# Deeper rotation of the input, residual and output tiles in the norm and output stages of a Hymba-style decoder trunk

## The chip, the cores and the metric

The kernel runs on one Trainium2 chip, the same program on all 8 cores, each with its own share of the batch and no traffic between them. The metric is the device time of the slowest core, in microseconds (us).

## What is computed

Each core takes one prompt sequence of 2048 rows, with 16 learned meta rows put ahead of it, and 16 decode sequences of 8 rows: 2192 rows (`TT`) of width 1024 (`D`).

```
xn   = rms_norm(h, norm1_w)
proj = xn @ w_in                               # 1024 x 7176
u_a, z_a, q, k, v, o, z_b, i_pre, f_pre = split(proj)
y_a  = pool_branch(u_a) * silu(z_a)            # causal windows 2/4/8/16
y_b  = mlstm(q, k, v, i_pre, f_pre) * sigmoid(o) * silu(z_b)
y    = concat(y_a, y_b) @ w_out                # 2048 x 1024
h    = h + y
out  = rms_norm(h, normf_w)                    # the meta rows are dropped
```

The states of the pooling and mLSTM branches are outputs too.

## The kernel before, in words

The work of a core is a fixed program, written out in order, with these stages one behind another:

1. Norm. The 2192 rows are cut into 18 tiles (`NTILES`) of 128 rows, the last of 16. For tile j the input rows come from HBM on SP's DMA queue (`load_x_tile`), ScalarE squares and sums them (`junk<-arena`), Ln and Exp on ScalarE give the factor (`stt`), VectorE scales the tile to bf16 (the TENSOR_SCALAR `arena<-arena,stt`), TensorE turns it in eight 128x128 transposes (`ps<-ident,arena`), and VectorE multiplies by `norm1_w` into `xnT` (the TENSOR_TENSOR `xnT<-ps,n1w`). The input tile rotates over 3 buffers, the bf16 tile over 2. VectorE's order in the program is: scale j, evict j, scale j + 1, evict j + 1. The memset of the small `stt` tile on GpSimd rotates over 4.
2. Gates, then the pooling branch in four groups, then the mLSTM branch in four heads. The diff touches none of them.
3. Output. `w_out` has been loaded over `xnT`. For each tile `p5_mm` issues 32 matmuls of 128x512 into two PSUM banks; there are four such pairs of banks, so tile j + 4 uses those of tile j. The first four tiles are computed together, a quarter of the 2048-deep sum at a time (4 x 32 = 128 matmuls), then their four epilogues (`p5_epi`) are issued, and from tile 4 on each tile's matmuls are followed by its epilogue. The epilogue of tile j issues the load of a later input tile on SP, adds PSUM and the input tile into `rt` (TENSOR_TENSOR `arena<-ps,arena`, called TT(j) below), gets the factor on ScalarE, writes `ot` (SCALAR_TENSOR_TENSOR `arena<-arena,stt`, STT(j) below), and issues the store of `ot` on SP. Buffers before: 3 input tiles, 2 `rt`, 2 `ot`. The loads of tiles 0 and 1 stand ahead of the matmuls, the load of tile j + 2 (call it x(j + 2)) at the head of epilogue j.

Every tile of a stage lies in one big SBUF area, `arena`, carved anew for each stage. Waits come from a small planner, class `FW`. Each engine's instructions are issued in the program's order; every buffer carries the events of its last writer and of its readers. At the start of a stage `phase_bufs` gives each of the stage's new buffers the list of all events so far as its writers, so that the first instruction that writes a buffer waits for all of them. The events of DMAs are counted by key (`xt0`, `ot1`, ...), and the count that is waited for is taken at the moment when the waiting instruction is put into the program:

```python
def add(ev):
    k, v = ev
    ...
    if isinstance(k, tuple):
        v = self.cnt[k]
    if need.get(k, 0) < v:
        need[k] = v
```

```python
def all_events(self):
    evs = []
    for k, v in self.cnt.items():
        if v > 0 and k != "sp":
            evs.append((k, v))
    return evs
```

A count that an engine has already waited for isn't waited for again. The keys of the input tiles are made in the norm stage, after its own `phase_bufs`, and are in the lists of all later stages. The keys of `ot` are made in the output stage, after its `phase_bufs`. All instructions carry one line, L158, since one helper issues them; they are told apart by tile names.

Of the kernel before, what the change touches and what calls it, by code (L numbers as in the profile page):

```python
# [7 lines left out]
BF16 = mybir.dt.bfloat16  # L8
# [3 lines left out]
D = 1024  # L12
# [171 lines left out]
def build_nc():  # L184
# [36 lines left out]
    with contextlib.ExitStack() as st:  # L221
# [66 lines left out]
        def phase_bufs(names):  # L288
            evs = fw.all_events()
            out = []  # L290
            for n in names:
                b = Buf(n)
                b.w = list(evs)
                B[n] = b
                out.append(b)
            return out

        def psb(bank):
# [17 lines left out]
              reads=[bf("ps5")], writes=[bf("ps5")])  # L316
        fw.op("dve", lambda e: e.tensor_scalar(out=mh4[:], in0=mh4[:], scalar1=0.25, scalar2=None, op0=ALU.mult),
              reads=[bf("mh4")], writes=[bf("mh4")])
# [15 lines left out]
        def load_x_tile(j, xt, xtb, key):  # L334
            c0, n = NTILES[j]
            segs = [(0, 16, meta, 0), (16, TP, xp, 16), (SOFF, TT, xs, SOFF)]
            for (a, b_, src, base) in segs:
                lo = max(c0, a)
                hi = min(c0 + n, b_)
                if lo < hi:  # L340
                    fw.dma("sp", lambda e, lo=lo, hi=hi, src=src, base=base: e.dma_start(
                        out=xt[lo - c0:hi - c0, :], in_=src[lo - base:hi - base, :]), key, writes=[xtb])
# [6 lines left out]
                                                func=AF.Exp, scale=-0.5), reads=[stb], writes=[stb])  # L349

        cv = Carve()
        xts = [cv.get([128, D]) for _ in range(3)]
        xbs = [cv.get([128, D], BF16) for _ in range(2)]
        xtB = phase_bufs(["xt0", "xt1", "xt2"])
        xbB = phase_bufs(["xb0", "xb1"])
        for j in range(18):
            c0, n = NTILES[j]
            xt, xtb = xts[j % 3], xtB[j % 3]
            xb, xbb = xbs[j % 2], xbB[j % 2]
            stile, stb = stt[j % 4], bf(f"stt{j % 4}")  # L360
            load_x_tile(j, xt, xtb, f"xt{j % 3}")
            fw.op("pool", lambda e, stile=stile: e.memset(stile[:], 0.0), writes=[stb])
            fw.op("act", lambda e, xt=xt, n=n, stile=stile: e.activation(out=junk[0:n, :], in_=xt[0:n, :], func=AF.Square,
                                                                        accum_out=stile[0:n, 0:1]),
                  reads=[xtb, stb], writes=[bf("junk"), stb])
            rstd_from_ss(stile, stb, 0, 1, 1.0 / D)
            fw.op("dve", lambda e, xt=xt, xb=xb, n=n, stile=stile: e.tensor_scalar(
                out=xb[0:n, :], in0=xt[0:n, :], scalar1=stile[0:n, 1:2], scalar2=None, op0=ALU.mult),
                reads=[xtb, stb], writes=[xbb])
            bank = 4 + (j % 2)  # L370
            pv = psb(bank).rearrange("p (k t) -> p k t", t=128)
            for k in range(8):
                fw.op("pe", lambda e, k=k, xb=xb, n=n, pv=pv: e.transpose(out=pv[:, k, 0:n], in_=xb[0:n, k * 128:(k + 1) * 128],
                                                                          identity=ident[0:n, 0:n]),
                      reads=[xbb, bf("ident")], writes=[PB[bank]], inc=(k == 7))
            fw.op("dve", lambda e, pv=pv, c0=c0, n=n: e.tensor_tensor(
                out=xnT[:, :, c0:c0 + n], in0=pv[:, :, 0:n], in1=n1w[:, :].unsqueeze(2).to_broadcast([128, 8, n]), op=ALU.mult),
                reads=[PB[bank], bf("n1w")], writes=[bf("xnT")])

        def proj_fm(wt, wb, f0, nf, tb, bank, src=None):  # L380
            c0, n = tb
            for k in range(8):
# [4 lines left out]
        cv = Carve()  # L387
# [11 lines left out]
              reads=[bf("bif")], writes=[bf("nbf")])  # L399
        for ti, tb in enumerate(TBLK):  # L400
# [6 lines left out]
                  reads=[PB[b0], bf("bif")], writes=[bf("G_ig")])  # L407
            fw.op("act", lambda e, b1=b1, c0=c0, n=n: e.activation(out=G_sp[:, c0:c0 + n], in_=ps[0:4, b1, 0:n], func=AF.Exp, scale=-1.0,
                                                                  bias=nbf[:, 0:1]),
                  reads=[PB[b1], bf("nbf")], writes=[bf("G_sp")])  # L410
# [3 lines left out]
              reads=[bf("G_sp")], writes=[bf("G_P")])  # L414
        for j in range(NSEQ):
# [3 lines left out]
                  reads=[bf("G_sp")], writes=[bf("G_P")])  # L419
        fw.op("dve", lambda e: e.tensor_tensor(out=G_gg[:], in0=G_ig[:], in1=G_P[:], op=ALU.add),  # L420
              reads=[bf("G_ig"), bf("G_P")], writes=[bf("G_gg")])
        fw.op("dve", lambda e: e.tensor_tensor_scan(out=G_Mx[:, 0:TP], data0=G_gg[:, 0:TP], data1=G_gg[:, 0:TP], initial=0.0,
                                                    op0=ALU.max, op1=ALU.max),
              reads=[bf("G_gg")], writes=[bf("G_Mx")])
        for j in range(NSEQ):
# [3 lines left out]
                  reads=[bf("G_gg"), bf("m0T")], writes=[bf("G_Mx")])  # L429
# [13 lines left out]
        def qrow(src, kind, row0, escale=1.0):  # L443
# [5 lines left out]
            else:  # L449
# [10 lines left out]
              reads=rdm, writes=[bf("Dall")])  # L460
        fw.op("dve", lambda e: e.tensor_tensor(out=Dall[:, 1:17], in0=G_Mx[:, 15:1936:128], in1=G_Mx[:, 143:TP:128], op=ALU.subtract),
              reads=rdm, writes=[bf("Dall")])
        fw.op("dve", lambda e: e.tensor_tensor(out=Dall[:, 17:33], in0=m0T[:, :], in1=G_Mx[:, SOFF + 7:TT:8], op=ALU.subtract),
              reads=rdm, writes=[bf("Dall")])
        fw.op("act", lambda e: e.activation(out=Dall[:], in_=Dall[:], func=AF.Exp), reads=[bf("Dall")], writes=[bf("Dall")])
        fw.op("dve", lambda e: e.tensor_tensor(out=msm[:, 0:1], in0=G_Mx[:, TP - 1:TP], in1=G_P[:, TP - 1:TP], op=ALU.subtract),
              reads=[bf("G_Mx"), bf("G_P")], writes=[bf("msm")])
        fw.op("dve", lambda e: e.tensor_tensor(out=msm[:, 1:17], in0=G_Mx[:, SOFF + 7:TT:8], in1=G_P[:, SOFF + 7:TT:8], op=ALU.subtract),
              reads=[bf("G_Mx"), bf("G_P")], writes=[bf("msm")])
        fw.dma("sp", lambda e: e.dma_start(out=m_prompt[:, :], in_=msm[:, 0:1]), "smallout", reads=[bf("msm")])  # L470
        fw.dma("sp", lambda e: e.dma_start(out=m_sample.rearrange("j h -> h j"), in_=msm[:, 1:17], **NCD), "smallout", reads=[bf("msm")])
        for ct, (c0, L) in enumerate(CHUNKS):
            bank = 4 + (ct % 2)
            fw.op("pe", lambda e, c0=c0, L=L, bank=bank: e.transpose(out=ps[0:L, bank, 0:96], in_=Qt[:, c0:c0 + L], identity=identf[0:96, 0:96]),
                  reads=[bf("Qt"), bf("cst")], writes=[PB[bank]])
# [3 lines left out]
                  reads=[PB[bank]], writes=[bf("tokQ")])  # L479
        for h in range(4):  # L480
# [3 lines left out]
                  reads=[bf("Dall"), bf("cst")], writes=[PB[bank]])  # L484
            fw.op("act", lambda e, h=h, bank=bank: e.activation(out=dec_bc[:, h, :], in_=ps[:, bank, 0:33], func=AF.Copy),
                  reads=[PB[bank]], writes=[bf("dec_bc")])
        for dc in range(2):
# [3 lines left out]
                  reads=[bf("sn_tok"), bf("cst")], writes=[PB[bank]])  # L491
            fw.op("act", lambda e, dc=dc, bank=bank: e.activation(out=nT_f[:, dc, :], in_=ps[:, bank, 0:64], func=AF.Copy),
                  reads=[PB[bank]], writes=[bf("nT_f")])
        fw.op("dve", lambda e: e.tensor_copy(out=nT_b[:], in_=nT_f[:]), reads=[bf("nT_f")], writes=[bf("nT_b")])

        cv = Carve()
# [137 lines left out]
        cv = Carve()  # L634
# [46 lines left out]
        for h in range(4):  # L681
# [4 lines left out]
            for dc in range(2):  # L686
                for tb in TBLK:
# [4 lines left out]
                          reads=[PB[bank]], writes=[bf("qT")])  # L692
# [3 lines left out]
                          reads=[PB[bank]], writes=[bf("kT")])  # L696
            wv, wvb = load_w(4096 + 256 * h)
            for dc in range(2):
                yb = 8 + 2 * h + dc
                for ti, tb in enumerate(TBLK):  # L700
# [7 lines left out]
                          reads=[PB[bo]], writes=[bf(f"tho{i2}")])  # L708
                    fw.op("act", lambda e: e.activation(out=thz[i2][:, 0:n], in_=ps[:, bz, 0:n], func=AF.Tanh, scale=0.5),
                          reads=[PB[bz]], writes=[bf(f"thz{i2}")])  # L710
                    fw.op("act", lambda e: e.activation(out=zsb[i2][:, 0:n], in_=ps[:, bz, 0:n], func=AF.Copy, scale=mh4[:, 2 * h + dc:2 * h + dc + 1]),
                          reads=[PB[bz], bf("mh4")], writes=[bf(f"zsb{i2}")])
                    fw.op("dve", lambda e: e.scalar_tensor_tensor(out=t1b[i2][:, 0:n], in0=thz[i2][:, 0:n], scalar=1.0,
                                                                  in1=zsb[i2][:, 0:n], op0=ALU.add, op1=ALU.mult),
                          reads=[bf(f"thz{i2}"), bf(f"zsb{i2}")], writes=[bf(f"t1b{i2}")])
                    fw.op("pool", lambda e: e.tensor_tensor(out=tho[i2][:, 0:n], in0=tho[i2][:, 0:n], in1=t1b[i2][:, 0:n], op=ALU.mult),
                          reads=[bf(f"tho{i2}"), bf(f"t1b{i2}")], writes=[bf(f"tho{i2}")])
                    fw.op("pool", lambda e: e.tensor_tensor(out=yT[:, yb, c0:c0 + n], in0=tho[i2][:, 0:n], in1=t1b[i2][:, 0:n], op=ALU.add),
                          reads=[bf(f"tho{i2}"), bf(f"t1b{i2}")], writes=[bf("yT")])
# [13 lines left out]
            if pre_v:  # L733
# [5 lines left out]
                for ct_ in range(NCH):  # L739
                    c0_, L_ = CHUNKS[ct_]  # L740
                    bk_ = nbank()
                    for k in range(8):
                        fw.op("pe", lambda e, k=k: e.matmul(out=ps[0:L_, bk_, 0:256], lhsT=xnT[:, k, c0_:c0_ + L_], rhs=wv[:, k, :],
                                                            start=(k == 0), stop=(k == 7)),
                              reads=[bf("xnT"), wvb], writes=[PB[bk_]], inc=(k == 7))
# [255 lines left out]
        fw.dma("sp", lambda e: e.dma_start(out=n_sample[:, :], in_=nn_tok[:, :]), "smallout", reads=[bf("nn_tok")])  # L1001

        cv = Carve()
        xts = [cv.get([128, D]) for _ in range(3)]
        rts = [cv.get([128, D]) for _ in range(2)]
        ots = [cv.get([128, D]) for _ in range(2)]
        nfw = cv.get([128, D])
        phase_bufs(["nfw"])
        fw.dma("sp", lambda e: e.dma_start(out=nfw[:], in_=normf_w.partition_broadcast(128)), "const", writes=[bf("nfw")])
        xtB = phase_bufs(["xt0", "xt1", "xt2"])  # L1010
        rtB = phase_bufs(["rt0", "rt1"])
        otB = phase_bufs(["ot0", "ot1"])
        def p5_mm(j, qs):
            c0, n = NTILES[j]
            b0 = (j % 4) * 2
# [7 lines left out]

        def p5_epi(j):
            c0, n = NTILES[j]
            xt, xtb = xts[j % 3], xtB[j % 3]
            rt, rtb = rts[j % 2], rtB[j % 2]
            ot, otb = ots[j % 2], otB[j % 2]
            stile, stb = stt[j % 4], bf(f"stt{j % 4}")
            b0 = (j % 4) * 2  # L1030
            if j + 2 < 18:
                load_x_tile(j + 2, xts[(j + 2) % 3], xtB[(j + 2) % 3], f"xt{(j + 2) % 3}")
            fw.op("dve", lambda e: e.tensor_tensor(out=rt[0:n, :].rearrange("p (a b) -> p a b", b=512),
                                                   in0=ps[0:n, b0:b0 + 2, :], in1=xt[0:n, :].rearrange("p (a b) -> p a b", b=512), op=ALU.add),
                  reads=[PB[b0], PB[b0 + 1], xtb], writes=[rtb])
            fw.op("pool", lambda e: e.memset(stile[:], 0.0), writes=[stb])
            fw.op("act", lambda e: e.activation(out=junk[0:n, :], in_=rt[0:n, :], func=AF.Square, accum_out=stile[0:n, 0:1]),
                  reads=[rtb, stb], writes=[bf("junk"), stb])
            rstd_from_ss(stile, stb, 0, 1, 1.0 / D)
            fw.op("dve", lambda e: e.scalar_tensor_tensor(out=ot[0:n, :], in0=rt[0:n, :], scalar=stile[0:n, 1:2],  # L1040
                                                          in1=nfw[0:n, :], op0=ALU.mult, op1=ALU.mult),
                  reads=[rtb, stb, bf("nfw")], writes=[otb])
            for (a_, b_, dst, base) in [(16, TP, y_prompt, 16), (SOFF, TT, y_sample, SOFF)]:
                lo = max(c0, a_)
                hi = min(c0 + n, b_)
                if lo < hi:
                    fw.dma("sp", lambda e, lo=lo, hi=hi, dst=dst, base=base: e.dma_start(out=dst[lo - base:hi - base, :],
                                                                                        in_=ot[lo - c0:hi - c0, :]),
                           f"ot{j % 2}", reads=[otb])

        load_x_tile(0, xts[0], xtB[0], "xt0")
        load_x_tile(1, xts[1], xtB[1], "xt1")
        for q4 in range(4):
            for j in range(4):
                p5_mm(j, [q4])
# [59 lines left out]
```

How the kernel before makes its waits and increments, by code:

```python
            def body(engine):  # L152
                for waits, fn, inc in self.prog[e]:
                    for k, v in waits:
                        engine.wait_ge(self.sem[k], v)
                    if fn is None:
                        continue
                    ins = getattr(engine, fn[0])(*fn[1], **fn[2])
                    if inc is not None:
                        ins.then_inc(self.sem[inc[0]], inc[1])
```

## Time and profile before

| what | value |
|---|---|
| median of 2 runs | 1230.9 us (1228.23 to 1233.56) |
| the profiled execution, its own time | 1231.34 us |
| its span, slowest core (core 7) | 1229.8 us |
| spans of the cores 0 to 7 | 1206.1, 1226.0, 1207.1, 1227.6, 1225.5, 1206.0, 1214.0, 1229.8 us |
| busy share of the span: TensorE, VectorE, ScalarE, GpSimd | 67%, 41%, 37%, 11% |
| TensorE's mean granted clock, core 7 | 0.835 |
| norm stage on core 7 | about 15 to 82 us |
| output stage on core 7 | 1094.85 us to the end |

The span runs from the first to the last instruction of a core; the execution's own time holds 1.5 us more. Busy time counts an engine's own instructions and not its waits.

### The profile page before, as it was taken

Reading aid. Unit: us, or ns where it says so; the run is one execution under the profiler, and the core shown is the slowest. Engines: PE = TensorE matmul, PEld = TensorE weight load, DVE = VectorE, ACT = ScalarE, POOL = GpSimd, SP = SyncE. Lnnn points to the kernel's source line nnn. Section 1 sums busy time; section 2 is a strip of 40 time slices with the busy share of each in tenths; the row PEclk is TensorE's granted clock in tenths of the full one; section 3 lists DMA queues with packets and bytes.
Section 4 is the critical chain, followed back from the end, with each engine's and each line's share of the span. In section 5 each row is a group of like instructions: output and inputs, shape, how many; then the busy total and the mean of one; then the engine's idle time right before and its main releaser. Section 6 shows DMA issues by size and latency. Waiting matters only on the chain.

```text
span 1229.8 us, 16228 instructions; the slowest of 8 cores (1206.0 to 1229.8 us)
## 1 busy us (share of the span) xinstructions
PE 823.4 (67%) x4718; PEld 442.8 (36%) x4718; DVE 507.4 (41%) x1016; ACT 455.6 (37%) x1293; POOL 138.4 (11%) x242
## 2 busy tenths in 40 slices
PE   0252357767475986657986649876469834669997
PEld 0221123323132444533444414454324523424443
DVE  1646217384852024761136730356600115732533
ACT  2531323222120345552456624456514425621322
POOL 0000100000001061010340010700102500000000
PEclk9996579979796997877987969978769965569999
DMA  5510071201004122329103294023391065313752
GB/s 105 169 57 1 14 102 18 35 1 18 18 1 53 24 61 68 96 65 124 18 21 100 87 88 75 1 78 103 49 124 18 1 123 126 94 49 92 230 171 90
DMA packets 82417, 85.14 MB, mean 69 GB/s; under 512 B 9346, under 2 KB 73082, under 8 KB 82314
## 3 DMA queue, kind: packets, MB, share of 16 engines
q1 hardware_dynamic: 49018, 64.69, 18.4%
q0 software_dynamic: 33312, 19.42, 14.0%
q8 instruction: 40, 0.66, 0.2%
q14 instruction: 47, 0.39, 0.2%
HBM read 76.11 MB, written 27.85 MB: 85 GB/s over the span
## 4 chain that ended last, share of the span: by engine, by line
PE 41%; DVE 20%; DMA 13%; issue 11%; ACT 10%; POOL 3%; DVEq 1%; SPq 1%; ACTq 0%; POOLq 0%
PE ps L158 41%; DVE arena L158 15%; DMA wslot<-w_in 6%; ACT arena L158 5%; ACT junk L158 2%; DMA xnT<-w_out 2%; DVE yT L158 2%; DVE stt L158 2%; ACT stt L158 2%; POOL arena L158 2%; DMA arena<-xp 2%; POOL yT L158 1%; DMA arena<-spool 1%; DVEq L155 1%; SPq L158 1%
## 5 line engine op out<-in xcount | busy, mean ns | idle before, releaser
L158 PE MATMUL ps<-xnT,wslot 128*128 128x512 bf16 (+1 forms) x1920 | 389.2, 363 | 32.3 <-DMA wslot<-w_in 31.3
L158 ACT ACTIVATE arena<-ps 128x512 f32<-128x512 f32 (+10 forms) x366 | 163.3, 465 | 431.2 <-PE ps L158 306.8
L158 PEld LDWEIGHTS ps<-xnT,wslot 128*128 128x128 bf16 x1920 | 180.0, 101 | 234.8 <-issue 68.5
L158 PE MATMUL ps<-arena 128*128 128x257 bf16 (+4 forms) x864 | 141.5, 302 | 148.0 <-DVE yT L158 49.1
L158 DVE SCALAR_TENSOR_TENSOR arena<-arena 128x512 f32<-128x512 f32 (+3 forms) x56 | 54.9, 980 | 265.3 <-ACT arena L158 246.5
L158 PEld LDWEIGHTS ps<-arena 128*128 128x128 bf16 (+1 forms) x864 | 84.1, 115 | 195.9 <-issue 178.8
L158 PE MATMUL ps<-xnT,yT 128*128 128x512 bf16 (+1 forms) x576 | 126.9, 383 | 1.3 <-DVE arena L158 1.0
L158 PE MATMUL ps<-ident,arena 128*128 128x128 bf16 (+2 forms) x432 | 63.1, 272 | 93.3 <-DVE arena L158 64.2
L158 DVE SCALAR_TENSOR_TENSOR arena<-arena,dec_bc,ps 128x514 f32<-128x514 f32 (+1 forms) x132 | 97.5, 742 | 0.6 <-PE ps L158 0.6
L158 PE MATMUL ps<-wslot,xnT 128*128 128x256 bf16 (+1 forms) x576 | 89.2, 312 | 6.8 <-ACT arena L158 6.8
L158 DVE TENSOR_TENSOR arena<-arena 128x2448 f32<-128x2448 f32 (+5 forms) x34 | 65.2, 1920 | 57.9 <-ACT arena L158 54.9
L158 ACT ACTIVATE arena<-arena 128x512 bf16<-128x512 f32 (+2 forms) x132 | 73.5, 608 | 31.1 <-DVE arena L158 27.8
L158 PEld LDWEIGHTS ps<-xnT,yT 128*128 128x128 bf16 (+1 forms) x576 | 56.5, 98 | 71.7 <-issue 5.4
L158 ACT ACTIVATE junk<-arena 128x1024 bf16<-128x1024 f32 (+1 forms) x36 | 38.0, 1056 | 117.3 <-DVE arena L158 94.3
L158 PEld LDWEIGHTS ps<-ident,arena 128*128 128x128 bf16 (+2 forms) x432 | 38.3, 118 | 107.1 <-issue 103.6
L158 ACT ACTIVATE stt<-stt 128x1 f32<-128x1 f32 (+1 forms) x180 | 36.5, 203 | 91.5 <-DVE stt L158 81.3
L158 PEld LDWEIGHTS ps<-wslot,xnT 128*128 128x128 bf16 (+1 forms) x576 | 60.0, 110 | 20.7 <-issue 8.4
L158 POOL MEMSET stt<- 128x16 f32 x108 | 11.1, 113 | 474.4 <-DVE arena L158 410.7
L158 DVE TENSOR_SCALAR arena<-ps,stt 128x256 bf16<-128x256 f32 (+1 forms) x72 | 39.1, 543 | 55.6 <-ACT stt L158 55.6
L158 POOL DMA_DIRECT2D wslot<-w_in x28 | 24.9, 898 | 321.8 <-PE ps L158 321.5
L158 ACT ACTIVATE junk<-ps 128x256 bf16<-128x256 f32 (+1 forms) x144 | 55.2, 383 | 13.8 <-ACT junk L158 0.4
L158 PE MATMUL ps<-cst,arena 96*128 96x96 f32 (+4 forms) x50 | 13.4, 326 | 69.3 <-ACT Dall L158 40.0
(66 smaller groups left out, 623.1 us busy)
## 6 DMA issues: line engine op xcount, KB each, us to landing
arena<-sC SPq DMA_DIRECT2D x64, 256.0 KB, 2.9
C_sample<-arena SPq DMA_DIRECT2D x64, 256.0 KB, 2.2
arena<-xp SPq DMA_DIRECT2D x30, 512.0 KB, 4.1
wslot<-w_in POOLq DMA_DIRECT2D x28, 512.0 KB, 13.9
y_prompt<-arena SPq DMA_DIRECT2D x15, 512.0 KB, 3.0
xnT<-w_out POOLq DMA_DIRECT2D x4, 1024.0 KB, 9.4
C_prompt<-arena SPq DMA_DIRECT2D x4, 256.0 KB
arena<-spool SPq DMA_DIRECT2D x2, 480.0 KB, 7.3
```

The source lines that it names most:

```text
L155: engine.wait_ge(self.sem[k], v)
L158: ins = getattr(engine, fn[0])(*fn[1], **fn[2])
```

## The change

The norm stage gets 8 input tiles and 3 bf16 tiles; the output stage gets 6 input tiles, 3 `rt` and 3 `ot`. In the output stage the loads of tiles 0 to 4 stand ahead of the matmuls, and epilogue j issues the load of tile j + 5. No computation is changed.

```diff
@@ norm stage
-        xts = [cv.get([128, D]) for _ in range(3)]
-        xbs = [cv.get([128, D], BF16) for _ in range(2)]
-        xtB = phase_bufs(["xt0", "xt1", "xt2"])
-        xbB = phase_bufs(["xb0", "xb1"])
+        NX1 = 8
+        xts = [cv.get([128, D]) for _ in range(NX1)]
+        xbs = [cv.get([128, D], BF16) for _ in range(3)]
+        xtB = phase_bufs([f"xt{i}" for i in range(NX1)])
+        xbB = phase_bufs(["xb0", "xb1", "xb2"])
...
-            load_x_tile(j, xt, xtb, f"xt{j % 3}")
+            load_x_tile(j, xt, xtb, f"xt{j % NX1}")
@@ output stage
-        xts = [cv.get([128, D]) for _ in range(3)]
-        rts = [cv.get([128, D]) for _ in range(2)]
-        ots = [cv.get([128, D]) for _ in range(2)]
+        NX5 = 6
+        xts = [cv.get([128, D]) for _ in range(NX5)]
+        rts = [cv.get([128, D]) for _ in range(3)]
+        ots = [cv.get([128, D]) for _ in range(3)]
...
-        xtB = phase_bufs(["xt0", "xt1", "xt2"])
-        rtB = phase_bufs(["rt0", "rt1"])
-        otB = phase_bufs(["ot0", "ot1"])
+        xtB = phase_bufs([f"xt{i}" for i in range(NX5)])
+        rtB = phase_bufs(["rt0", "rt1", "rt2"])
+        otB = phase_bufs(["ot0", "ot1", "ot2"])
@@ p5_epi
-            if j + 2 < 18:
-                load_x_tile(j + 2, xts[(j + 2) % 3], xtB[(j + 2) % 3], f"xt{(j + 2) % 3}")
+            jn = j + NX5 - 1
+            if jn < 18:
+                load_x_tile(jn, xts[jn % NX5], xtB[jn % NX5], f"xt{jn % NX5}")
@@ ahead of the matmuls
-        load_x_tile(0, xts[0], xtB[0], "xt0")
-        load_x_tile(1, xts[1], xtB[1], "xt1")
+        for j_ in range(NX5 - 1):
+            load_x_tile(j_, xts[j_], xtB[j_], f"xt{j_}")
```

## Rows read from the trace of the kernel before

**Rows 1.** The page's costliest groups: the matmuls of the output stage (busy, mean ns | idle before).

```profile
L158 PE MATMUL ps<-xnT,yT 128*128 128x512 bf16 (+1 forms) x576 | 126.9, 383 | 1.3 <-DVE arena L158 1.0
```

**Rows 2.** Waits on core 7, 0 to 80 us (us in total, times, longest).

```profile
DVE xnT L158 <- PE ps L158: 22.6, 17, 1.3
ACT junk L158 <- DMA arena<-xp: 18.5, 13, 1.9
...
DVE arena L158 <- ACT stt L158: 11.1, 2, 10.7
```

**Rows 3.** Timeline of core 7, norm stage (start, us, engine, what, [idle before <- releaser]).

```profile
60.76 0.74 DVE L158 TENSOR_SCALAR arena<-arena,stt 128x1024 bf16<-128x1024 f32 x1
...
61.65 1.01 PE L158 MATMUL ps<-ident,arena 128*128 128x128 bf16 x8 [2.21 <-DVE arena L158]
...
62.84 1.23 DVE L158 TENSOR_TENSOR xnT<-ps,n1w 128x1024 bf16<-128x1024 bf16 x1 [1.34 <-PE ps L158]
...
63.98 0.75 DVE L158 TENSOR_SCALAR arena<-arena,stt 128x1024 bf16<-128x1024 f32 x1
...
77.34 0.75 DVE L158 TENSOR_SCALAR arena<-arena,stt 128x1024 bf16<-128x1024 f32 x1 [0.39 <-ACT stt L158]
```

**Rows 4.** The chain that ended last, core 7, start of the norm stage (start, us, what).

```profile
17.15 4.57 DMA arena<-xp
```

**Rows 5.** Core 7, output stage: SP's timeline row of x(0) to x(2), SP's own waits.

```profile
1107.71 8.01 SPq L158 DMA_DIRECT2D arena<-xp  x3
...
SPq L155 <- DMA arena<-xp: 9.4, 3, 3.7
```

**Rows 6.** Timeline of core 7, the first epilogues of the output stage.

```profile
1121.22 1.23 DVE L158 TENSOR_TENSOR arena<-ps,arena 128x1024 f32<-128x1024 f32 x1 [26.66 <-PE ps L158]
...
1124.53 1.28 DVE L158 SCALAR_TENSOR_TENSOR arena<-arena,stt 128x1024 f32<-128x1024 f32 x1 [2.08 <-ACT stt L158]
...
1126.28 0.42 SPq L158 DMA_DIRECT2D arena<-xp  x1
1131.29 1.23 DVE L158 TENSOR_TENSOR arena<-ps,arena 128x1024 f32<-128x1024 f32 x1 [5.47 <-DMA arena<-xp]
1132.66 42.68 PE L158 MATMUL ps<-xnT,yT 128*128 128x512 bf16 x197 [0.97 <-DVE arena L158]
...
1135.80 1.22 DVE L158 TENSOR_TENSOR arena<-ps,arena 128x1024 f32<-128x1024 f32 x1
```

**Rows 7.** The chain of core 0 around its first epilogue.

```profile
1088.06 8.56 DMA arena<-xp
...
1097.74 1.24 DVE arena L158
```

**Rows 8.** Timeline of core 3: x(0) to x(2), TT(0), TT(1), TensorE on tile 5.

```profile
1104.94 8.57 SPq L158 DMA_DIRECT2D arena<-xp  x3
...
1118.14 1.22 DVE L158 TENSOR_TENSOR arena<-ps,arena 128x1024 f32<-128x1024 f32 x1 [26.81 <-PE ps L158]
...
1129.09 1.23 DVE L158 TENSOR_TENSOR arena<-ps,arena 128x1024 f32<-128x1024 f32 x1 [6.36 <-DMA arena<-xp]
...
1130.46 29.73 PE L158 MATMUL ps<-xnT,yT 128*128 128x512 bf16 x137 [1.86 <-DVE arena L158]
```

**Rows 9.** Spans and granted clocks: core 3.

```profile
core 3: 1227.6 us, clock 0.841
```

**Rows 10.** Timelines of cores 0, 2 and 6: TensorE after a stall of the output stage.

```profile
1099.12 7.07 PE L158 MATMUL ps<-xnT,yT 128*128 128x512 bf16 x31 [2.83 <-DVE arena L158]
...
1100.23 8.75 PE L158 MATMUL ps<-xnT,yT 128*128 128x512 bf16 x32 [3.84 <-DVE arena L158]
...
1114.01 11.25 PE L158 MATMUL ps<-xnT,yT 128*128 128x512 bf16 x38 [3.25 <-DVE arena L158]
```

**Rows 11.** Stretches of cores 2 and 6 (busy by engine, then granted clock, DMA share, GB/s).

```profile
1102.23:1104.23 2.00, 2.00 (x6) 0.76 (x5) 1.22 (x1) 0.00 (x0) 0.11 (x1) 0.50 0.00 0
...
1116.00:1118.00 2.00, 2.00 (x6) 0.76 (x5) 2.00 (x2) 0.00 (x0) 0.11 (x1) 0.50 0.00 0
```

More of the change, by code:

```diff
@@ L351, in build_nc @@
         cv = Carve()
-        xts = [cv.get([128, D]) for _ in range(3)]
-        xbs = [cv.get([128, D], BF16) for _ in range(2)]
-        xtB = phase_bufs(["xt0", "xt1", "xt2"])
-        xbB = phase_bufs(["xb0", "xb1"])
+        NX1 = 8
[3 more added lines that the diff above has]
+        xbB = phase_bufs(["xb0", "xb1", "xb2"])
         for j in range(18):
             c0, n = NTILES[j]
-            xt, xtb = xts[j % 3], xtB[j % 3]
-            xb, xbb = xbs[j % 2], xbB[j % 2]
+            xt, xtb = xts[j % NX1], xtB[j % NX1]
+            xb, xbb = xbs[j % 3], xbB[j % 3]
             stile, stb = stt[j % 4], bf(f"stt{j % 4}")
-            load_x_tile(j, xt, xtb, f"xt{j % 3}")
+            load_x_tile(j, xt, xtb, f"xt{j % NX1}")
             fw.op("pool", lambda e, stile=stile: e.memset(stile[:], 0.0), writes=[stb])
@@ L1025, in p5_epi @@
             c0, n = NTILES[j]
-            xt, xtb = xts[j % 3], xtB[j % 3]
-            rt, rtb = rts[j % 2], rtB[j % 2]
-            ot, otb = ots[j % 2], otB[j % 2]
+            xt, xtb = xts[j % NX5], xtB[j % NX5]
+            rt, rtb = rts[j % 3], rtB[j % 3]
+            ot, otb = ots[j % 3], otB[j % 3]
             stile, stb = stt[j % 4], bf(f"stt{j % 4}")
             b0 = (j % 4) * 2
-            if j + 2 < 18:
-                load_x_tile(j + 2, xts[(j + 2) % 3], xtB[(j + 2) % 3], f"xt{(j + 2) % 3}")
+            jn = j + NX5 - 1
+            if jn < 18:
+                load_x_tile(jn, xts[jn % NX5], xtB[jn % NX5], f"xt{jn % NX5}")
             fw.op("dve", lambda e: e.tensor_tensor(out=rt[0:n, :].rearrange("p (a b) -> p a b", b=512),
@@ L1048, in p5_epi @@
                                                                                         in_=ot[lo - c0:hi - c0, :]),
-                           f"ot{j % 2}", reads=[otb])
-        load_x_tile(0, xts[0], xtB[0], "xt0")
-        load_x_tile(1, xts[1], xtB[1], "xt1")
+                           f"ot{j % 3}", reads=[otb])
+        for j_ in range(NX5 - 1):
+            load_x_tile(j_, xts[j_], xtB[j_], f"xt{j_}")
         for q4 in range(4):
```

## The prediction

> **What bounds the kernel now.** The change touches two stages, so I read those two and not the page's shares. First the waits of the norm stage: who is late there? Then its timeline, for one whole period; then the page's row of the output stage's matmuls, to see whether TensorE ever waits; and last the timeline and SP's queue around the first epilogues, since whatever is wrong with a rotation shows while it starts.
>
> The norm stage is not bound by its loads, though ScalarE's waits look so: 13 waits on the input's DMA, 18.5 us [rows 2]. These are ScalarE's spare time. VectorE, in the same stretch, waited on ScalarE twice, one of them the start of the stage: 11.1 less 10.7 leaves 0.4 us. What repeats is VectorE's wait for the transposes, 22.6 us in 17 waits. The timeline shows the loop: scale at 60.76, transposes at 61.65, eviction at 62.84, next scale at 63.98 [rows 3]: 3.22 us for a tile. VectorE works in order and the next scale stands behind this tile's eviction, so the period is scale, transposes, eviction, with no load in it. Only one scale was late, that at 77.34, by 0.39 us: tile 16, whose rows come by two DMAs one behind the other.
>
> The output stage is bound by TensorE: 126.9 us busy, 1.3 us idle [rows 1]. One input tile and one store move in the roughly 7 us that TensorE takes for a tile. A deeper rotation has nothing to hide there but the first epilogues, and those are worth a close look.
>
> **The one stall there.** TT(1) sat idle 5.47 us until an input DMA had landed [rows 6]. Its own input tile had been loaded long before. The DMA that let it go was issued at 1126.28, and by the program that is x(3), which TT(1) doesn't use. The planner's rule says why: TT(1) is the first to write `rt1`, so it waits for every event of the stage's list, and for a DMA key it takes the count at that point of the program. x(3) stands just ahead of TT(1) and has key `xt0`. So a first write to an `rt` buffer waits for every load issued so far, the next tiles' too. x(3) in turn stands in SP's queue behind the store of tile 0, which waits for STT(0). The loop is TT(0), ScalarE, STT(0), store, x(3), landing, TT(1): 1131.29 - 1121.22 = 10.07 us on core 7, 1129.09 - 1118.14 = 10.95 us on core 3 [rows 6, 8]. Without such a wait epilogues follow each other in 1135.80 - 1131.29 = 4.51 us [rows 6]. Core 0 shows the same for TT(0), the first writer of `rt0`: it was let go by x(2), landing 8.56 us after 1088.06, and started at 1097.74, 1.12 us later, the time of the rest of its waits [rows 7].
>
> The rule holds on SP too. x(1) is the first write to its buffer, so it waits until x(0) has landed, and x(2) until x(1) has: SP waited three times, 9.4 us [rows 5]. Three issues took 8.01 us from the first's start to the last's end; less 0.35 us for the last issue, two steps of 3.83 us. On core 3 (8.57 - 0.35)/2 = 4.11 us [rows 8]. TensorE pays only 0.97 us on core 7 and 1.86 us on core 3, before tile 5, which needs the banks that TT(1) empties.
>
> **The change part by part, norm stage.** Five more input tiles take away the 0.4 us before tile 16. The third bf16 tile is worth nothing: the transposes of tile j - 2 are over before scale j. The eight loads at the start go out at once, as three do now, since no key of the input tiles is yet in that stage's list. x(0) now lands after 4.57 us with two loads behind it [rows 4]. With seven behind it I bound the extra by 0 and by 5 x 4.57/3 = 7.6 us (all eight sharing evenly); I take 0, because x(0) landed in 4.57 us where a lone one takes 3.83, so that two behind it cost 0.7 us at the very most. The cover is that tiles 1 and 2 land in front of use. Sum: -0.4 us. Other stages: up to five more counts waited for once by each engine, 1.12 us / 16 = 0.07 us each at most (core 0's last waits, by my count of 16 keys), 0.35 us, where VectorE and ScalarE have slack in the gates. Bounds 0 and 0.35 us; I take 0.
>
> **Output stage.** Three things move.
>
> (a) Five loads stand ahead, and epilogue 0 adds x(5), all six to buffers written for the first time. So they go one after another. On core 7, x(5) is issued at 1107.71 + 5 x 3.83 = 1126.9 and lands at 1130.7. TT(0), first to write `rt0`, now waits for x(5), no longer for x(2) alone. Add 1.12 us of other waits: TT(0) at 1131.8, against 1121.22. Core 3: 1104.94 + 6 x 4.11 = 1129.6, TT(0) at 1130.7, against 1118.14.
>
> (b) TT(1) still waits as the first writer of `rt1`, now for x(6), whose key `xt0` has risen and which stands in SP's queue behind the store of tile 0. The same loop: +10.07 us on core 7, +10.95 on core 3.
>
> (c) `rt2` is new, so TT(2) pays it a second time, for x(7), key `xt1`. The loop again. From TT(3) on all three `rt` have been written and the false wait is over. The third `ot` adds nothing: its first writer STT(2) stands behind TT(2), with the same counts.
>
> Who waits: TensorE. Tile 4 needs TT(0)'s banks, tile 5 TT(1)'s, tile 6 TT(2)'s. TensorE starts 1132.66 - 1131.29 = 1.37 us after the start of the TT it needs [rows 6]. A tile lasts 6.90 us from first to next first: 7.07 to the last end on core 0 [rows 10], less the last matmul's 0.38 against a step of about 0.22 [rows 1].
> Core 7: TT(1) 1141.9, TT(2) 1152.0, tile 6 starts at 1153.3. Before: 1132.66 + 6.90 = 1139.6. Later by 13.8 us.
> Core 3: TT(1) 1141.6, TT(2) 1152.6, tile 6 at 1153.9. Before: 1130.46 + 6.90 = 1137.4. Later by 16.6 us.
> What is late next? Nothing: with 4.5 us for an epilogue against 6.9 us for a tile, and four pairs of banks, VectorE catches up before tile 11, and the tail is the same.
>
> (d) The clock. A stall can cost more than itself. After 2.83 us idle core 0 ran a tile in 7.07 us; after 3.84 us core 2 took 8.75 us [rows 10], at a granted clock of 0.50, the 1.2 GHz level [rows 11]; core 6 fell to 0.50 after 3.25 us, with another stall shortly ahead. So a fall costs 1.7 us. The stall ahead of tile 4, 7 us or more, will make it fall, but tile 4 at 8.75 us still ends ahead of TT(1), so that costs nothing. The stall ahead of tile 6 is the loop less a tile: 3.2 us on core 7, 4.05 us on core 3. On core 3 I count 1.7 us, and bound it by 0 and 3.4 us.
>
> The sum, by the core that ends last: core 3, 1227.6 [rows 9] + 16.6 + 1.7 - 0.4 = 1245.5 us; core 7, 1229.8 + 13.8 - 0.4 = 1243.2, or 1244.9 with the fall. The execution's own time is 1231.34 - 1229.8 = 1.5 us above the span, which gives 1247.0 us, and the median of the runs shown lies 0.4 us under the profiled one: 1246.5 us, 15.6 us or 1.3% slower. That is within 2%, about what a measurement of this kernel can tell from no change.
>
> **Two rules weighed.** ScalarE's idle time ahead of each tile repeats at 1.3 to 1.9 us, 13 times [rows 2]. The Trainium skill (Perfetto Trace Analysis, Optimization Strategy) says that a gap which keeps repeating on the engine that should be saturated can mean too few buffers. By it the norm stage would give back 18.5 us; by the rows, where VectorE's loop is the period, 0.4 us. The rule asks for the engine that should be saturated, and here that isn't ScalarE. The steps of SP's queue are 3.83 us. The Trainium skill (DMA: Bandwidth & Descriptors, Anatomy of one DMA) fits a GpSimd-issued DMA by about 2.0 us and its bytes at 436 GB/s, for 512 KB an estimate of 3.2 us; six steps would then end 3.8 us sooner, and the sum be about 3.8 us less. The trace has the duration, so it is used.
>
> **The rivals.**
> 1. *The false waits don't bind*, because the loads land before TensorE has done tile 0. Then the stage starts as before or 1 us better, and with the norm stage's 0.4 us the time is 1230.9 - 1.4 = 1229.5 us: not slower. It decides at an SP step of (1119.7 - 1107.71)/6 = 2.0 us, where 1119.7 is TT(0)'s start less 22 waits of 0.07 us, by my count of the keys. For it: the loads are early in the stage. Against it: steps of 3.83 and 4.11 us, and TT(1)'s 5.47 us, which remain in any case. This would also be the result if my reading of the planner were wrong. Chance 0.08.
> 2. *A crowded HBM.* The six loads in a row cover the time when other cores store. One x(2) took 8.56 us on core 0 [rows 7], 4.7 us over a step. One such on the last core ahead of each of TT(0) and TT(1) gives 1246.5 + 2 x 4.7 = 1255.9 us. It decides if the late cores also overlap; they are the last to arrive, when the early ones already store, and x(3) on core 7 took 5.0 us, from 1126.28 to TT(1) [rows 6]. Chance 0.12.
> 3. *The norm stage is load-bound* after all, and ScalarE's 18.5 us come back: 1246.5 - 18.1 = 1228.4 us. Against it: the period of 3.22 us adds up from VectorE and TensorE alone. Chance 0.03.
> 4. *The eight loads share evenly*, +7.6 us at the start: 1254 us. Chance 0.04.
>
> **How the numbers follow.** My forecast has 0.73. Its own range: steps and loops at the short end (3.83 us, 10.07 us, no fall of the clock) give 1242 us; falls of 3.4 us and loops 1 us longer each give 1250 us; the two runs before differ by 5 us in themselves, so 1239 to 1252 us. To hold 8 in 10 the range reaches to 1237 and 1254 us, which takes in part of rivals 2 and 4 and leaves out rivals 1 and 3. The bound of 2% is 1255.5 us above and 1206.3 us below. Faster by over 2%: 0.01. Slower by over 2%: half of rival 2 and a little of 4, 0.08. Within 2%: 0.91.
>
> **What would show it.** In the changed kernel's profile: SP's input loads of the output stage six in a row, each about 3.8 to 4.1 us behind the other; TT(0) about 10 to 12 us later against TensorE's first matmul of the stage, let go by a DMA of the input; TT(0), TT(1) and TT(2) 10 to 11 us apart, TT(3) 4.5 us behind TT(2); TensorE idle three times, 8 to 10, 1.5 to 3 and 3 to 4 us; the norm stage with 3.22 us per tile and no load wait on ScalarE. I am wrong if TT(0) starts right behind TensorE, if TT(2) isn't let go by a DMA, or if the norm stage moves by over 1 us.

## The result, and the profile after

The changed kernel takes 1244.26 us (median of 11 runs), the kernel before 1228.13 us (10 runs, those shown above among them). Ratios, here and below, leave out the few executions in which the cores of one die ran longer at a lower clock: without them the medians are 1242.79 and 1228.04 us. The ratio is 1.012, 95% interval 1.0103 to 1.0138, so the kernel is 1.2% or some 15 us slower, and that is clear of no change.

The page of the changed kernel has the output stage's matmuls in this row (busy, mean ns | idle before):

```profile
L158 PE MATMUL ps<-xnT,yT 128*128 128x512 bf16 (+1 forms) x576 | 128.2, 385 | 14.2 <-DVE arena L158 13.9
```

TensorE waits 14.2 us on core 3, the core that ends last now, where it waited 1.3 us on core 7, the last one before [rows 1]; 13.9 us of it are waits for the epilogues' additions on VectorE. The work is the same. Where the idle time lies, the timeline of core 3 shows (start, us, engine, what, [idle before <- releaser]):

```profile
1095.76 29.54 PE L158 MATMUL ps<-xnT,yT 128*128 128x512 bf16 x128 [0.33 <-DVE yT L158]
...
1109.47 18.67 SPq L158 DMA_DIRECT2D arena<-xp  x6
1132.61 1.23 DVE L158 TENSOR_TENSOR arena<-ps,arena 128x1024 f32<-128x1024 f32 x1 [37.14 <-issue]
1133.98 8.49 PE L158 MATMUL ps<-xnT,yT 128*128 128x512 bf16 x32 [8.69 <-DVE arena L158]
...
1143.64 1.22 DVE L158 TENSOR_TENSOR arena<-ps,arena 128x1024 f32<-128x1024 f32 x1 [6.44 <-DMA arena<-xp]
1145.01 7.07 PE L158 MATMUL ps<-xnT,yT 128*128 128x512 bf16 x32 [2.54 <-DVE arena L158]
...
1153.37 1.22 DVE L158 TENSOR_TENSOR arena<-ps,arena 128x1024 f32<-128x1024 f32 x1 [5.14 <-DMA arena<-xp]
1154.74 35.56 PE L158 MATMUL ps<-xnT,yT 128*128 128x512 bf16 x164 [2.66 <-DVE arena L158]
...
1157.88 1.22 DVE L158 TENSOR_TENSOR arena<-ps,arena 128x1024 f32<-128x1024 f32 x1
```

Read it beside [rows 6, 8]. Six loads stand in a row where three did, and TT(0) starts 23.1 us after the first, 36.9 us after TensorE began the stage; before it was 26.5 us on core 3. TT(0), TT(1) and TT(2) lie 11.03 and 9.73 us apart, TT(3) 4.51 us behind TT(2). TensorE has three stalls, 8.69, 2.54 and 2.66 us. The wait ahead of TT(0) is put down to "issue", since the last thing that let it go was VectorE's own list of waits; the chain of waits tells what stood ahead of that list (start, us, what):

```profile
1109.47 3.96 DMA arena<-xp
...
1127.81 3.68 DMA arena<-xp
...
1131.51 0.02 DVEq L155
```

The six loads follow each other without a gap, the last of them lands at 1131.49, and only then does the rest of VectorE's waits begin, 1.1 us, as on core 0 before [rows 7].

The clock, in stretches of core 3 (busy by engine, then granted clock, DMA share, GB/s):

```profile
1134.00:1136.00 2.00, 2.00 (x5) 0.68 (x6) 0.08 (x1) 1.63 (x4) 0.00 (x0) 0.50 0.00 0
1136.00:1138.00 2.00, 2.00 (x9) 0.80 (x8) 1.20 (x1) 0.00 (x0) 0.11 (x1) 0.78 0.00 0
...
1155.00:1159.00 4.00, 4.00 (x20) 1.81 (x19) 2.32 (x2) 1.39 (x4) 0.11 (x1) 1.00 0.03 13
```

After 8.69 us idle TensorE ran at 0.50, the 1.2 GHz level, for its first 2 us and more, and tile 4 took 8.49 us; after 2.66 us it kept 1.00, 2.4 GHz.

The norm stage's waits, 0 to 80 us, core 3 (us in total, times, longest), beside [rows 2]:

```profile
DVE xnT L158 <- PE ps L158: 22.6, 17, 1.3
...
ACT junk L158 <- POOL stt L158: 13.9, 10, 1.4
DVE arena L158 <- ACT stt L158: 11.2, 1, 11.2
```

ScalarE no longer waits for a load once the stage runs. It waits for a memset on GpSimd instead, and GpSimd's memsets wait for VectorE. VectorE's wait for the transposes is the same 22.6 us, and its second wait for ScalarE is gone.

### The profile page after: what moved, and what is told of

It reads as the page before. It is cut to its first block, busy times and chain, and to the rows that moved or that the text cites. A ratio compares the mean times of both kernels' runs of the same rounds, so it can differ in the third digit from the quotient of the medians.

```text
span 1245.0 us, 16223 instructions; the slowest of 8 cores (1215.5 to 1245.0 us)
## 1 busy us (share of the span) xinstructions
PE 823.7 (66%) x4718; PEld 441.8 (35%) x4718; DVE 506.8 (41%) x1016; ACT 456.0 (37%) x1293; POOL 138.4 (11%) x242
## 3 DMA queue, kind: packets, MB, share of 16 engines
q0 software_dynamic: 33312, 19.42, 13.9%
## 4 chain that ended last, share of the span: by engine, by line
PE 39%; DVE 19%; DMA 15%; ACT 11%; issue 11%; POOL 3%; SPq 1%; DVEq 1%; ACTq 0%; POOLq 0%
PE ps L158 39%; DVE arena L158 15%; DMA wslot<-w_in 7%; ACT arena L158 5%; ACT junk L158 3%; DMA arena<-xp 3%; DVE yT L158 2%; DMA xnT<-w_out 2%; DVE stt L158 2%; ACT stt L158 2%; POOL arena L158 2%; DMA arena<-spool 1%; POOL yT L158 1%; DMA n_prompt<-arena 1%; SPq L158 1%
## 5 line engine op out<-in xcount | busy, mean ns | idle before, releaser
L158 PE MATMUL ps<-xnT,yT 128*128 128x512 bf16 (+1 forms) x576 | 128.2, 385 | 14.2 <-DVE arena L158 13.9
```

The costliest lines, as they stand in the source:

```text
L158: ins = getattr(engine, fn[0])(*fn[1], **fn[2])
```

## The experiments

All ratios are to the kernel before in the same set of runs, and the trace shown of each run is of its last core. The theory was the one of the prediction: first writes in the output stage wait for loads that they don't use. The rivals: that deeper prefetch costs by crowding, that the norm stage's part gives or costs something, and that serial loads are the cost themselves.

**The norm part alone** (the output stage as before).

> Theory (planner's waits in the output stage): the norm part is worth the 0.4 us before tile 16, 1227.7 us, a ratio of 1.000; VectorE's period of 3.22 us stays, ScalarE's load waits of 18 us go without any gain in time. Rival (the depth itself costs, by loads that crowd each other): eight loads at once delay x(0), up to 7 us slower. Rival (the norm stage was load-bound): 18 us faster.

Measured: 1228.41 us, ratio 0.9993, interval 0.998 to 1.0007. No gain, no loss. ScalarE's waits for loads are gone here too, and it gave nothing: the stage isn't bound by them. The 0.4 us that I counted is below what this can tell.

**The output part alone** (the norm stage as before).

> Theory: the whole loss is here, 1244.7 us, ratio 1.013; TensorE idle three times ahead of tiles 4, 5 and 6, some 14 us in all. Rival (norm part costs too): well under 1244, say 1236 us.

Measured: 1232.83 us, ratio 1.0032, interval 1.001 to 1.0054. A clear miss: I expected the whole loss, and this is a quarter of it. So two parts that cost 0 and 4 us alone cost 15 us together. The trace of its core 3:

```profile
1112.08 12.77 SPq L158 DMA_DIRECT2D arena<-xp  x6
1124.71 1.23 DVE L158 TENSOR_TENSOR arena<-ps,arena 128x1024 f32<-128x1024 f32 x1 [26.93 <-PE ps L158]
...
1134.61 1.23 DVE L158 TENSOR_TENSOR arena<-ps,arena 128x1024 f32<-128x1024 f32 x1 [5.30 <-DMA arena<-xp]
1135.98 7.07 PE L158 MATMUL ps<-xnT,yT 128*128 128x512 bf16 x32 [0.80 <-DVE arena L158]
...
1145.48 1.23 DVE L158 TENSOR_TENSOR arena<-ps,arena 128x1024 f32<-128x1024 f32 x1 [6.28 <-DMA arena<-xp]
1146.85 33.36 PE L158 MATMUL ps<-xnT,yT 128*128 128x512 bf16 x146 [3.81 <-DVE arena L158]
```

The six issues take 12.77 us, not 18.67, and TT(0) waits for TensorE again; TT(1) and TT(2) still wait for loads, 9.9 and 10.9 us apart. The planner's code has the explanation. The stage's list holds only the keys that exist by then, and `xt3` to `xt7` are made by the changed norm stage. Without them no first write waits for x(3) to x(5).

**Eight names.** To test that, the output part as changed and the old norm stage, 3 and 2 buffers, with one edit:

```diff
-            load_x_tile(j, xt, xtb, f"xt{j % 3}")
+            load_x_tile(j, xt, xtb, f"xt{j % 8}")
```

> The output part as changed, the norm stage with its 3 and 2 buffers as before, but its load keys named over 8 instead of 3. Theory, mended after the output part alone gave only 1.003: keys xt3 to xt5 have to exist before the output stage for x(3) to x(5) to be queued one after another and for TT(0) to wait for x(5). So eight names alone bring the rest of the loss: ratio 1.012, TT(0) some 37 us after TensorE's last work of VectorE, six loads over 18 us. Rival (the norm stage's depth changes the phase between cores, and that costs): 1.003 as without it.

Measured: 1250.82 us (4 runs), ratio 1.0147, interval 1.0087 to 1.0208, a wide one, since the three runs in it took 1240.06, 1244.15 and 1257.48 us. It lies clear of the 1.0032 without the names and holds the 1.012 of the changed kernel: the whole loss is back, from names of semaphores alone. Its core 3:

```profile
1105.65 18.32 SPq L158 DMA_DIRECT2D arena<-xp  x6
1128.21 1.23 DVE L158 TENSOR_TENSOR arena<-ps,arena 128x1024 f32<-128x1024 f32 x1 [36.79 <-issue]
1129.58 9.40 PE L158 MATMUL ps<-xnT,yT 128*128 128x512 bf16 x32 [7.58 <-DVE arena L158]
```

**Keys of their own, deep and shallow.** The loads of the output stage get new names, in the changed kernel and in the kernel before; buffers, depth and the order of all DMAs stay. The edit of the deep one (the shallow one renames its own three loads alike):

```diff
-                load_x_tile(jn, xts[jn % NX5], xtB[jn % NX5], f"xt{jn % NX5}")
+                load_x_tile(jn, xts[jn % NX5], xtB[jn % NX5], f"yt{jn % NX5}")
...
-            load_x_tile(j_, xts[j_], xtB[j_], f"xt{j_}")
+            load_x_tile(j_, xts[j_], xtB[j_], f"yt{j_}")
```

> The changed kernel with names of their own for the output stage's input-load keys, so that they stand in no first-write list; depth and order of all DMAs stay. Theory: SP issues x(0) to x(5) back to back once the meta rows are in, TT(0) starts as soon as TensorE is done with tile 0, TT(1) and TT(2) follow at 4.5 us, no stall is left: 1228.1 - 0.4 - 1.5 = 1226.2 us, ratio 0.9985. Rival (the deeper prefetch costs by crowding the HBM): six loads at once are worse than six in a row, 1240 us or more.

> The kernel before with the same new key names, 3 input tiles and 2 residual tiles. Theory: the 5.5 us wait of TT(1) goes and with it TensorE's 1 to 1.9 us ahead of tile 5: 1226.6 us, ratio 0.999; depth adds nothing measurable over this. Rival (depth hides load time once the waits are gone): the deep one is 2 us or more faster than this.

Measured: deep 1227.84 us, ratio 0.9992 (0.998 to 1.0005); shallow 1227.39 us, ratio 0.999 (0.9971 to 1.001). The loss is gone and depth adds nothing. The deep one's core 5:

```profile
1107.00 2.76 SPq L158 DMA_DIRECT2D arena<-xp  x6
1119.13 1.23 DVE L158 TENSOR_TENSOR arena<-ps,arena 128x1024 f32<-128x1024 f32 x1 [26.11 <-PE ps L158]
1123.64 1.22 DVE L158 TENSOR_TENSOR arena<-ps,arena 128x1024 f32<-128x1024 f32 x1
...
L158 PE MATMUL ps<-xnT,yT 128*128 128x512 bf16 (+1 forms) x576 | 126.3, 383 | 0.3 <-DVE yT L158 0.3
```

Six loads go out in 2.76 us, TT(1) follows TT(0) at 4.51 us, TensorE's idle time is 0.3 us. Of these six the median one took 7.0 us from issue to landing, about twice a step of the queue, but nobody waits for them: the rival that the deeper prefetch costs by crowding falls. The 1 to 1.9 us that this should win over the kernel before are seen in the idle time, but not told from no change in the times.

**A third residual tile alone**, in the kernel before.

```diff
-        rts = [cv.get([128, D]) for _ in range(2)]
+        rts = [cv.get([128, D]) for _ in range(3)]
...
-        rtB = phase_bufs(["rt0", "rt1"])
+        rtB = phase_bufs(["rt0", "rt1", "rt2"])
...
-            rt, rtb = rts[j % 2], rtB[j % 2]
+            rt, rtb = rts[j % 3], rtB[j % 3]
```

> The kernel before with a third residual tile and nothing else. Theory: TT(2) becomes a first write too and takes the loop of 10 to 11 us once more, TensorE idle 3 to 4 us ahead of tile 6: ratio 1.0025 to 1.004. Rival (a third residual tile can only help or do nothing): 1.000.

Measured: 1234.4 us, ratio 1.0032, interval 1.001 to 1.0055. Its core 1:

```profile
1131.04 1.22 DVE L158 TENSOR_TENSOR arena<-ps,arena 128x1024 f32<-128x1024 f32 x1 [5.59 <-DMA arena<-xp]
...
1141.15 1.22 DVE L158 TENSOR_TENSOR arena<-ps,arena 128x1024 f32<-128x1024 f32 x1 [5.52 <-DMA arena<-xp]
1142.52 27.75 PE L158 MATMUL ps<-xnT,yT 128*128 128x512 bf16 x120 [3.05 <-DVE arena L158]
```

TT(0), TT(1) and TT(2) are 10.2 and 10.1 us apart, and TensorE stands still 1.08 us ahead of tile 5 and 3.05 us ahead of tile 6: one buffer more is one first write more.

**Two residual tiles** in the changed kernel, the same edit backwards.

> The changed kernel with 2 residual tiles. Theory: TT(2) follows TT(1) at 4.5 us, the idle time ahead of tile 6 (2.7 us in the changed kernel's trace) goes: 1.010 against before. Rival: 1.012, as the changed kernel.

Measured: 1241.1 us (4 runs), ratio 1.0086, interval 1.0054 to 1.0118. The size is as expected, though the interval reaches near the rival's 1.012. The trace is clearer; its core 7:

```profile
1136.80 1.23 DVE L158 TENSOR_TENSOR arena<-ps,arena 128x1024 f32<-128x1024 f32 x1 [5.31 <-DMA arena<-xp]
1138.17 32.10 PE L158 MATMUL ps<-xnT,yT 128*128 128x512 bf16 x148 [0.81 <-DVE arena L158]
...
1141.30 1.22 DVE L158 TENSOR_TENSOR arena<-ps,arena 128x1024 f32<-128x1024 f32 x1
1146.26 1.28 DVE L158 SCALAR_TENSOR_TENSOR arena<-arena,stt 128x1024 f32<-128x1024 f32 x1 [3.73 <-DMA arena<-xp]
```

TT(2) follows TT(1) at 4.5 us, and there are two stalls, 6.64 and 0.81 us, none ahead of tile 6. STT(2), the first to write `ot2`, now waits for the load that TT(2) no longer waits for, 3.73 us, and TensorE doesn't feel it.

**An early touch.** In the changed kernel VectorE writes a column of each residual tile ahead of the loads; SP's own first writes stay.

```diff
+        for i_ in range(3):
+            fw.op("dve", lambda e, i_=i_: e.memset(rts[i_][:, 0:1], 0.0), writes=[rtB[i_]])
         for j_ in range(NX5 - 1):
             load_x_tile(j_, xts[j_], xtB[j_], f"xt{j_}")
```

> The changed kernel, with VectorE writing one column of each residual tile ahead of the stage's loads, so that TT(0) to TT(2) are no first writes; SP still queues x(0) to x(5) one after another. Theory: the queue alone hurts nobody, x(j) lands before TT(j) needs it: no stall, ratio 0.999. Rival (the serial loads are the cost themselves): TT(0) to TT(3) still late, 1.008 or more.

Measured: 1232.21 us, ratio 1.0018, interval 1.0 to 1.0036. Most of the loss is gone; the ratio is above the expected 0.999 and hardly told from no change. The trace of core 1 shows that a false wait is left:

```profile
1120.11 1.22 DVE L158 TENSOR_TENSOR arena<-ps,arena 128x1024 f32<-128x1024 f32 x1 [13.02 <-PE ps L158]
...
1130.68 1.28 DVE L158 SCALAR_TENSOR_TENSOR arena<-arena,stt 128x1024 f32<-128x1024 f32 x1 [9.34 <-DMA arena<-xp]
1131.88 1.22 DVE L158 TENSOR_TENSOR arena<-ps,arena 128x1024 f32<-128x1024 f32 x1
```

TT(0) is on time, but STT(0) is the first to write `ot0`, and now pays the wait that TT(0) had paid for it; TT(1) stands behind it in VectorE's queue, and TensorE stands still 1.29 us ahead of tile 5. I had written of the output tiles that they add nothing, which holds only as long as `rt` pays.

**Both touched.** The same with the output tiles too:

```diff
+            fw.op("dve", lambda e, i_=i_: e.memset(ots[i_][:, 0:1], 0.0), writes=[otB[i_]])
```

> The changed kernel, with VectorE writing one column of every residual and every output tile ahead of the stage's loads; SP still queues x(0) to x(5). Theory, mended after touching the residual tiles alone left STT(0) as a first writer: no epilogue waits for a later load now, TensorE has no stall of the stage but the 0.3 us at its start, ratio 0.999, as with keys of their own. Rival (the queue of serial loads costs by itself): TT(1) to TT(3) wait for their tiles, 1.002 or more.

Measured: 1227.57 us, ratio 0.9985, interval 0.9967 to 1.0003. Core 2:

```profile
1103.12 19.52 SPq L158 DMA_DIRECT2D arena<-xp  x6
1114.80 1.23 DVE L158 TENSOR_TENSOR arena<-ps,arena 128x1024 f32<-128x1024 f32 x1 [13.57 <-PE ps L158]
1119.31 1.22 DVE L158 TENSOR_TENSOR arena<-ps,arena 128x1024 f32<-128x1024 f32 x1
```

SP's loads still go one after another, for 19.52 us, and nobody is late: the queue of serial loads costs only through VectorE's first writes.

**Eight input tiles** in the output stage of the changed kernel (`NX5 = 8`).

> The changed kernel with 8 input tiles in the output stage instead of 6, so that x(0) to x(7) are queued one after another ahead of TT(0). Theory: two more steps of 3.6 us each move TT(0), TT(1) and TT(2) by 7.2 us: 1.012 + 0.006 = 1.018. Rival (only the number of first writes counts): 1.012.

Measured: 1249.83 us (4 runs), ratio 1.0171, interval 1.0136 to 1.0205. Its core 5:

```profile
1105.13 25.17 SPq L158 DMA_DIRECT2D arena<-xp  x8
...
1135.98 8.64 PE L158 MATMUL ps<-xnT,yT 128*128 128x512 bf16 x32 [14.43 <-DVE arena L158]
```

Eight issues take 25.17 us where six took 18.67, and the first stall is 14.43 us where it was 8.69. The loss grows with the number of loads ahead of TT(0).

**The norm stage's order.** My claim was that VectorE's own order makes the period of 3.22 us. So the changed kernel with keys of their own, in two forms, with the eviction of tile j put behind the scaling of tile j + 1 (the edit in short):

```diff
+            if pend:
+                pend.pop()()                      # evicts tile j - 1
             bank = 4 + (j % 2)
...
-            fw.op("dve", ... out=xnT[:, :, c0:c0 + n] ...)
+            def evict(pv=pv, c0=c0, n=n, bank=bank):
+                fw.op("dve", ... out=xnT[:, :, c0:c0 + n] ...)
+            pend.append(evict)
```

> The changed kernel with keys of their own, and in the norm stage VectorE scales tile j + 1 ahead of evicting tile j, 8 input tiles. Theory (the period of 3.22 us is VectorE's wait for the transposes): the period falls to VectorE's own 0.74 + 1.23 us or ScalarE's 1.8 us, some 2.0 us, 17 periods shorter by 1.2 us: 20 us faster, ratio 0.984. Rival (the loads bound the stage near 3 us): 0.998.

> As order_deep, but the norm stage has its 3 input tiles and 2 bf16 tiles as before. Theory: with the new order the load is in the loop: scale j frees the tile, the load takes 4.0 to 4.6 us, ScalarE 1.8 us, in three periods, so 2.3 us for each: 15 us faster, ratio 0.988, 5 us behind order_deep. Rival (depth is worth nothing in this stage in any order): the same as order_deep.

Measured: deep 1204.38 us, ratio 0.9789 (0.9757 to 0.9821); shallow 1212.36 us, ratio 0.9852 (0.9819 to 0.9885), 4 runs each, three of the deep one in its ratio. Both gain more than expected, some 26 and 18 us in place of 20 and 15. The deep one beats both kernels, by 2.1% against the kernel before. Core 0 of it, scales and evictions:

```profile
29.21 0.74 DVE L158 TENSOR_SCALAR arena<-arena,stt 128x1024 bf16<-128x1024 f32 x1
29.87 1.22 DVE L158 TENSOR_TENSOR xnT<-ps,n1w 128x1024 bf16<-128x1024 bf16 x1
...
31.00 0.74 DVE L158 TENSOR_SCALAR arena<-arena,stt 128x1024 bf16<-128x1024 f32 x1
31.66 1.21 DVE L158 TENSOR_TENSOR xnT<-ps,n1w 128x1024 bf16<-128x1024 bf16 x1
...
58.75 5.59 PE L158 MATMUL ps<-xnT,wg 128*4 128x512 bf16 x19 [1.17 <-DVE nbf L158]
```

The period is 1.79 us in place of 3.22, and the gates begin at 58.75, where they began at 81.60 on core 6 of the norm part alone. In the shallow one VectorE's scales lie mostly 2.4 to 2.7 us apart, and nearly every one stands behind a wait for ScalarE, which waits for a load; a few of core 2:

```profile
42.85 0.75 DVE L158 TENSOR_SCALAR arena<-arena,stt 128x1024 bf16<-128x1024 f32 x1 [0.86 <-ACT stt L158]
43.28 1.06 ACT L158 ACTIVATE junk<-arena 128x1024 bf16<-128x1024 f32 x1 [0.53 <-DMA arena<-xp]
...
45.21 0.75 DVE L158 TENSOR_SCALAR arena<-arena,stt 128x1024 bf16<-128x1024 f32 x1 [0.47 <-ACT stt L158]
```

Depth is worth 8 us here, once the engine that set the period has been freed. The runs of the two in their ratios don't overlap (1203.78 to 1204.75 us, 1211.08 to 1215.43 us). In the traces the gates of the shallow one begin 12.8 us later, at 71.53; why only 8 us of that are left at the end is open.

## Why the prediction was right, point by point

- **Norm stage, -0.4 us.** The late scale of tile 16 is gone from the trace, the period is unchanged, and the part alone gave 0.9993. The x(0) load landed 5.14 us after its issue on core 3 with seven loads behind it, against 4.84 us there before: 0.3 us more, where the bound was 7.6 us, and rival 4 falls. Rival 3 falls with the part alone. But -0.4 us is the part's worth only by itself: its names bring the rest of the output stage's loss, the step from 1.0032 to 1.012, some 11 us.
- **(a) Six serial loads and TT(0).** Shown, but the reason was incomplete. I put the serial loads down to buffers written for the first time; they also need the keys `xt3` to `xt5` to be in the list, and those come from the norm stage's part. The output part alone (1.0032) and the eight names (1.0147) show it. The forecast for the whole change held because the change happened to bring these keys along; for the output part alone the same reasoning gave 1.013 and was wrong. TT(0) came 36.9 us after TensorE's first matmul of the stage, against 26.5 us before, 10.3 us later where I had 12.6. The step was (18.67 - 0.35)/5 = 3.66 us, where I took 4.11 us for core 3. Six steps make 2.7 us too much.
- **(b) The loop for TT(1)**: 11.03 us against 10.95. **(c) The loop for TT(2)**: 9.73 us against 10.95. That `rt2` brings it is shown from both sides, added (1.0032) and taken away (the third stall gone). Its 9.73 us lie below the short end that I took, 10.07.
- **Stalls.** Forecast 8 to 10, 1.5 to 3 and 3 to 4 us; measured 8.69, 2.54, 2.66. Together 13.9 us against 1.9 us before on core 3: +12.0 us. With the 1.4 us that tile 4 took longer that is about the +13.2 us of the stage, below.
- **(d) The clock.** It fell after the first stall, and tile 4 took 1.4 us more, swallowed by the wait for TT(1) as forecast. The 1.7 us for a fall after the third stall wasn't paid on core 3, where TT(2) came 1.2 us sooner and the stall was 2.66 us. On cores 4 and 6 of the same execution third stalls of 3.67 and 3.44 us did bring the clock down, to 0.50 and 0.51; these cores didn't end last.
- **The sum.** For core 3 I had +16.6 + 1.7 = 18.3 us in the output stage; it took 1245.0 - 1095.76 = 149.2 us against 1227.6 - 1091.61 = 136.0 us, so +13.2 us. The 5.1 us between them are the step (2.7 us too much), the second loop (1.2 us) and the clock (1.7 us), less 0.4 us by which x(0) was issued later in the stage. The steps are below even the 3.83 us of the short end. Core 3 nevertheless ended at 1245.0, near the 1245.5 foretold, because it began the output stage 4.15 us later than before. That start varies between cores and executions in stages whose code the change doesn't touch; between the cores that ended last in the two profiles the stage grew by 149.2 - 135.0 = 14.3 us. So 15.6 us against a measured 1.2%, 14.8 us, is the right mechanism for this change; that core 3 came so close to its forecast is luck, a stage 5 us cheaper than forecast and a start 4 us later.
- **Rival 1** (false waits don't bind) is refuted by the trace and by the keys of their own. **Rival 2** (crowding) didn't happen on the last core, with steps of 3.66 us, nor on the others that end late (0, 4 and 6), where the six issues took 18.1 to 19.2 us. On the four early cores (1, 2, 5 and 7) they took 23.8 to 25.4 us and the first stall was 12.7 to 14.1 us; on each of them one load of the six took 9.1 to 10.7 us. These cores still ended at 1215.5 to 1224.5 us. Before the change x(2) took 10.6 and 11.5 us on cores 2 and 5 already, so the slow load doesn't need six in a row; what brings it is open.

The repeating gap on ScalarE is a good test of the Trainium skill (Perfetto Trace Analysis, Optimization Strategy), by which such a gap on the engine that should be saturated can mean too few buffers. With the old order more buffers filled ScalarE's gaps with another wait, 13.9 us of it, and gave nothing (0.9993). With VectorE's order mended the same kind of gap did come from too few buffers: VectorE waited for ScalarE, ScalarE for loads, and depth gave 0.6%. The trace agrees with the rule once the period hangs on that engine.

For the price of a load, the Trainium skill (DMA: Bandwidth & Descriptors, Anatomy of one DMA) would give an estimate of 3.2 us for 512 KB by its fit for DMAs issued by GpSimd; these are issued by SP, and the measured step was 3.66 us: six steps by that estimate end 2.8 us too early.

## What to carry to other kernels

Ask of every buffer that a rotation adds who writes it first and what that write waits for: where a planner gives fresh buffers a list of all events and counts DMAs at the time of use, each new buffer buys one more wait for the newest load, and a deeper prefetch makes that load a later one. Two edits that cost little alone can cost more together, here 0 and 0.3% against 1.2%, through names of semaphores in one stage and depth in another, so time the parts and the whole. Before buffers are added, find what sets the period; here depth was worth nothing until an in-order engine's program was reordered, and 0.6% after it.

## What was not expected of the hardware

VectorE's instructions, back to back, start closer than their durations say: in the reordered norm stage an eviction starts 0.66 us after a scale that lasts 0.74 us, and two instructions of 0.74 and 1.22 us repeat every 1.79 us. I had counted 2.0 us. Over 17 periods that is some 4 us of the 6 by which the gain of 26 us exceeded the 20 expected; the keys of their own, 1 us by their ratio, weren't in the 20 either.
